# Cross-attention: dividing by the softmax sum after the value product instead of before it, and the expert bias in one row group

## What was changed

The probabilities are no longer divided by their sums before the transposes. TensorE transposes them as they come from the exponential; the value product has the transposed probabilities as its stationary operand and the values (64 columns a head) as its moving one, so its result has tokens on the partitions; VectorE multiplies that 128x256 result by the reciprocal sums (`o`), TensorE transposes it in two pieces, and VectorE copies it out as `oT`. Apart from this, the gates and the down biases are held once: 32 rows instead of 64, and one load of the biases instead of two.

```diff
@@ -1052,7 +1052,7 @@
         ident, before, ones = sb("ident_x", [P, P]), sb("before", [P, P]), sb("ones", [P, P])
         w_out, w_mq = e.w_rows, sb("w_mq", [P, KD, MH * MHD])
         w_mo, rw = sb("w_mo", [P, 2, D]), sb("rw", [P, KD, NE])
-        bdown = sb("bdown", [2 * NE, D // 2])
+        bdown = sb("bdown", [NE, D])
         g_o, g_m, g_e = sb("g_o", [P, KD]), sb("g_m", [P, KD]), sb("g_e", [P, D])
         g_q, rb, iota, ebase = sb("g_q", [P, MHD]), sb("rb", [P, NE]), sb("iota", [P, NE]), sb("ebase", [P, NE])
         eps = sb("eps_x", [P, 1])
@@ -1065,10 +1065,10 @@
         qT = sb("qT_x", [P, 2, P])
         pr, pT = sb("pr_x", [P, MH, N_MEM]), sb("pT_x", [P, 2 * MH, P])
         mx, rs = sb("mx_x", [P, NT, MH]), sb("rs_x", [P, NT, MH])
-        oT = sb("oT_x", [P, 2, P])
+        o, oT = sb("o_x", [P, MH, MHD]), sb("oT_x", [P, 2, P])
         lg, m8, i8, i8f = sb("lg", [P, NT, NE]), sb("m8", [P, NT, 8]), sb("i8", [P, NT, 8], U32), sb("i8f", [P, NT, 8])
         g4, gs, hot, tmp = sb("g4", [P, NT, TOPK]), sb("gs", [P, NT, 2]), sb("hot", [P, TOPK, NE]), sb("tmp", [P, TOPK, NE])
-        mask, gm, gmT, where = sb("mask", [P, NE]), sb("gm", [P, 2, NE]), sb("gmT", [2 * NE, P]), sb("where", [P, NE])
+        mask, gm, gmT, where = sb("mask", [P, NE]), sb("gm", [P, NE]), sb("gmT", [NE, P]), sb("where", [P, NE])
         slf, slot = sb("slf", [P, NT, TOPK]), sb("slot", [P, NT, TOPK], U32)
 
         s_first, s_wmq, s_wmo, s_rest, s_set = sem("x_first"), sem("x_wmq"), sem("x_wmo"), sem("x_rest"), sem("x_set")
@@ -1076,10 +1076,10 @@
         s_h3st = [sem(f"x_h3_stored{i}") for i in range(2)]
         s_x3st = sem("x_x3_stored")
         s_sc, s_dv, s_ak = e.dma_sem("x_scattered"), sem("x_dve"), sem("x_act")
-        m = {n: sem("x_m_" + n) for n in ("yn yT yTd o1 x1 h2 h2T h2Td q qsum qd qT qTd s mx p pn pT pTc O oTd mo x2 h3 h3T h3Td lg gx g4 "
+        m = {n: sem("x_m_" + n) for n in ("yn yT yTd o1 x1 h2 h2T h2Td q qsum qd qT qTd s mx p pT pTc O on oT oTd mo x2 h3 h3T h3Td lg gx g4 "
                                           "msk rk gmT slot bd x3 ssy ss1 qn ss2").split()}
         C = CREDIT
-        N_FIRST, N_REST = 5, 10
+        N_FIRST, N_REST = 5, 9
         DEEP = 4
 
         def tiles_of(t):
@@ -1110,7 +1110,7 @@
                 load(1)
                 sp.dma_start(w_mo[:, :, :], e.w_mo[0].rearrange("(k p) n -> p k n", p=P)).then_inc(s_wmo, 16)
                 for dst, src in ((g_e[:, :], e.g_moe_norm[0].partition_broadcast(P)),
-                                 (rw[:, :, :], e.router_w[0].rearrange("(k p) n -> p k n", p=P)), (bdown[0:NE, :], e.b_down[0][:, 0:D // 2]), (bdown[NE:, :], e.b_down[0][:, D // 2:]),
+                                 (rw[:, :, :], e.router_w[0].rearrange("(k p) n -> p k n", p=P)), (bdown[:, :], e.b_down[0]),
                                  (before[:, :], e.c_before), (ones[:, :], e.c_ones),
                                  (rb[:, :], e.router_b[0].partition_broadcast(P)), (iota[:, :], e.c_iota.partition_broadcast(P)),
                                  (ebase[:, :], e.c_ebase.partition_broadcast(P)),
@@ -1233,10 +1233,6 @@
                         step(dve.reciprocal(sq4[:, b, :], sq4[:, b, :]))
                         step(dve.tensor_tensor(q[:, :, :], q[:, :, :], bcast(sq4[:, b, :].unsqueeze(2), [P, MH, MHD]), ALU.mult))
                         dve.tensor_tensor(q[:, :, :], q[:, :, :], bcast(g_q[:, :].unsqueeze(1), [P, MH, MHD]), ALU.mult).then_inc(m["qd"], 1)
-                    if c is not None:
-                        wait("p", c, MH)
-                        step(dve.reciprocal(rs[:, c, :], rs[:, c, :]))
-                        dve.tensor_tensor(pr[:, :, :], pr[:, :, :], bcast(rs[:, c, :].unsqueeze(2), [P, MH, N_MEM]), ALU.mult).then_inc(m["pn"], 1)
                     if d is not None:
                         wait("lg", d)
                         step(dve.tensor_tensor(lg[:, d, :], ps[:, 7, 0:NE], rb[:, :], ALU.add))
@@ -1250,6 +1246,7 @@
                     if c is not None:
                         wait("pT", c)
                         turned(pT[:, :, :], ps[:, 0:2, :], None).then_inc(m["pTc"], 1)
+                        step(dve.reciprocal(rs[:, c, :], rs[:, c, :]))
                     if b is not None:
                         wait("qT", b)
                         dve.tensor_copy(qT[:, :, :], ps[:, 6, 0:256].rearrange("p (j n) -> p j n", n=P)).then_inc(m["qTd"], 1)
@@ -1259,8 +1256,7 @@
                         step(dve.tensor_scalar(g4[:, d, :], g4[:, d, :], gs[:, d, 1:2], None, ALU.mult))
                         step(dve.tensor_copy(tok[:, d, :, 1:2].bitcast(F32).rearrange("p k o -> p (k o)"), g4[:, d, :]))
                         step(dve.tensor_tensor(tmp[:, :, :], hot[:, :, :], bcast(g4[:, d, :].unsqueeze(2), [P, TOPK, NE]), ALU.mult))
-                        step(dve.tensor_reduce(gm[:, 0, :], tmp[:, :, :].rearrange("p k e -> p e k"), AX.X, ALU.add))
-                        dve.tensor_copy(gm[:, 1, :], gm[:, 0, :]).then_inc(m["msk"], 1)
+                        dve.tensor_reduce(gm[:, :], tmp[:, :, :].rearrange("p k e -> p e k"), AX.X, ALU.add).then_inc(m["msk"], 1)
                     if t + 1 < NT:
                         normed_y(t + 1)
                     if a is not None:
@@ -1269,12 +1265,13 @@
                         dve.tensor_tensor(halves(x[:, a % NX, :]), ps[:, 2:4, :], halves(x[:, a % NX, :]), ALU.add).then_inc(m["x1"], 1)
                     if c is not None:
                         wait("O", c)
-                        dve.tensor_copy(oT[:, :, :], ps[:, 6, 0:256].rearrange("p (j n) -> p j n", n=P)).then_inc(m["oTd"], 1)
+                        dve.tensor_tensor(o[:, :, :], ps[:, 6, 0:256].rearrange("p (h d) -> p h d", d=MHD),
+                                          bcast(rs[:, c, :].unsqueeze(2), [P, MH, MHD]), ALU.mult).then_inc(m["on"], 1)
                     if d is not None:
                         wait("rk", d)
                         step(dve.tensor_tensor(where[:, :], ps[:, 7, 0:NE], e.cnt[:, :], ALU.add))
                         step(dve.tensor_tensor(e.cnt[:, :], e.cnt[:, :], ps[:, 7, NE:2 * NE], ALU.add))
-                        dve.tensor_copy(gmT[:, :], ps[0:2 * NE, 7, 2 * NE:2 * NE + P]).then_inc(m["gmT"], 1)
+                        dve.tensor_copy(gmT[:, :], ps[0:NE, 7, 2 * NE:2 * NE + P]).then_inc(m["gmT"], 1)
                         step(dve.tensor_tensor(where[:, :], where[:, :], ebase[:, :], ALU.add))
                         step(dve.tensor_tensor(tmp[:, :, :], hot[:, :, :], bcast(where[:, :].unsqueeze(1), [P, TOPK, NE]), ALU.mult))
                         step(dve.tensor_reduce(slf[:, d, :], tmp[:, :, :], AX.X, ALU.add))
@@ -1283,6 +1280,9 @@
                         wait("s", b)
                         step(dve.tensor_reduce(mx[:, b, :].rearrange("p (j c) -> p c j", c=2), ps[:, 4:6, :].rearrange("p c (j n) -> p c j n", n=N_MEM), AX.X, ALU.max))
                         dve.tensor_scalar(mx[:, b, :], mx[:, b, :], -1.0, None, ALU.mult).then_inc(m["mx"], 1)
+                    if c is not None:
+                        wait("oT", c)
+                        dve.tensor_copy(oT[:, :, :], ps[:, 6, 0:256].rearrange("p (j n) -> p j n", n=P)).then_inc(m["oTd"], 1)
                     if a is not None:
                         wait("ss1", a)
                         step(dve.reciprocal(s1[:, a:a + 1], s1[:, a:a + 1]))
@@ -1353,7 +1353,7 @@
                             pe.wait_ge(s_rest, C + 16 * N_REST)
                         project(h3T, rw, slice(0, NE), 7).then_inc(m["lg"], 1)
                     if c is not None:
-                        wait("pn", c)
+                        wait("p", c, MH)
                         wait("yTd", t)
                         wait("x2", t - 3)
                         for j in range(2 * MH):
@@ -1370,17 +1370,14 @@
                         wait("pTc", c)
                         wait("qTd", t - 1)
                         wait("oTd", t - 3)
-                        for pair in range(MH // 2):
-                            for k in range(2):
-                                for h in range(2):
-                                    j = 2 * pair + h
-                                    mm = pe.matmul(ps[h * MHD:(h + 1) * MHD, 6, pair * P:(pair + 1) * P], e.vmem[:, k, j, :], pT[:, 2 * j + k, :], start=(k == 0), stop=(k == 1))
+                        for j in range(2 * MH):
+                            mm = pe.matmul(ps[:, 6, (j // 2) * MHD:(j // 2 + 1) * MHD], pT[:, j, :], e.vmem[:, j % 2, j // 2, :], start=(j % 2 == 0), stop=(j % 2 == 1))
                         mm.then_inc(m["O"], 1)
                     if d is not None:
                         wait("msk", d)
                         pe.matmul(ps[:, 7, 0:NE], before[:, :], mask[:, :], start=True, stop=True)
                         pe.matmul(ps[:, 7, NE:2 * NE], ones[:, :], mask[:, :], start=True, stop=True)
```

(10 more changed lines are left out.)

## The computation

```python
def memory_cross_attention(h, mem_n, w_mq, w_mkv, g_mq, g_mk, w_mo):
    q = rms_norm((h @ w_mq).reshape(B, S, MEM_HEADS, MEM_HD), g_mq)   # 4 heads of 64
    ...
    s = jnp.einsum('bqhd,bkhd->bhqk', q, k).astype(jnp.float32) * MEM_HD ** -0.5
    p = jax.nn.softmax(s, axis=-1)
    o = jnp.einsum('bhqk,bkhd->bqhd', p.astype(v.dtype), v).reshape(B, S, MEM_HEADS * MEM_HD)
    return o @ w_mo

def moe_ffn(h, router_w, router_b, w_gate_up, b_gate_up, w_down, b_down):
    ...
    top_logit, top_idx = lax.top_k(logits, TOP_K)      # 4 of 32 experts
    gates = jax.nn.softmax(top_logit, axis=-1)
    ...
        return act @ w_down[e] + b_down[e]             # times the gate, summed over a token's experts
```

## The kernel as it stood

| | |
|---|---|
| time, median of 3 runs | 3139.69 us (3137.65 to 3146.01) |
| profiled execution | 3146.01 us, span 3144.1 us |
| TensorE busy in the span | 2763.8 us (88%) |
| VectorE busy in the span | 1128.8 us (36%) |
| ScalarE busy in the span | 592.6 us (19%) |

### Its profile

One profiled execution on the slowest core, in us unless ns is written; L12 is line 12 of the kernel. 1 busy time (PEld: TensorE's weight loads), 2 busy tenths in 40 slices (PEclk: granted clock), 3 DMA queues, 4 the chain that ended last, 5 costly groups with the idle time before them and its releaser, 6 DMA issues.

```text
span 3144.1 us, 41620 instructions
## 1 busy us (share of the span) xinstructions
PE 2763.8 (88%) x12024; PEld 1369.8 (44%) x12025; DVE 1128.8 (36%) x2933; ACT 592.6 (19%) x1582; POOL 221.7 (7%) x188
## 2 busy tenths in 40 slices
PE   6999599999789954999999899999898999899995
PEld 3555456666455531344444343443333344344332
DVE  2666257767536641222221212221222222122221
ACT  1222155555423410010000000010001000000000
POOL 0000000000001111000000101001010010100110
PEclk9999589999989966999999999999999999899998
DMA  8322563030112118766556867587877676745870
GB/s 293 81 61 63 118 181 79 14 91 15 50 59 74 41 47 310 262 230 257 196 170 208 310 245 255 184 311 242 307 282 260 239 247 238 285 169 177 303 289 14
DMA packets 294805, 570.21 MB, mean 181 GB/s; under 512 B 78894, under 2 KB 117806, under 8 KB 274232
## 3 DMA queue, kind: packets, MB, share of 16 engines
q1 hardware_dynamic: 255853, 530.28, 47.5%
q0 software_dynamic: 21152, 38.52, 5.4%
q10 hardware_dynamic: 17707, 0.22, 0.3%
HBM read 542.67 MB, written 69.88 MB: 195 GB/s over the span
## 4 chain that ended last, share of the span: by engine, by line
PE 51%; issue 3%; DMA 3%; DVE 2%; ACT 1%; ACTq 1%; POOL 0%; POOLq 0%; DVEq 0%; SPq 0%
PE ps L1814 29%; PE ps L1898 17%; PE ps L1910 2%; PE ps L1787 2%; DMA out<-ys_e,dst 2%; DVE gu L1715 1%; PE ps L1792 1%; ACT aT L1633 1%; DMA xg<-d_h,src 1%; DMA wg<-in_w_gate_up 1%; ACT xT_e L1613 0%; DVE gg L1718 0%; ACTq L1526 0%; DMA src<-d_tok 0%; POOL out L1595 0%
## 5 line engine op out<-in xcount | busy, mean ns | idle before, releaser
L1814 PE MATMUL ps<-wg,xT_e 128*64 128x512 f32 (+2 forms) x4032 | 1031.0, 599 | 33.1 <-issue 27.8
L1814 PEld LDWEIGHTS ps<-wg,xT_e 128*64 128x64 f32 (+2 forms) x4032 | 391.4, 146 | 642.3 <-issue 642.3
L1898 PE MATMUL ps<-w_rows,aT 128*128 128x512 f32 x1152 | 538.7, 624 | 41.5 <-issue 24.5
L1715 DVE TENSOR_TENSOR gu<-ps,bias 64x512 f32<-64x512 f32 (+2 forms) x252 | 173.6, 689 | 594.7 <-PE ps L1814 533.0
L1898 PEld LDWEIGHTS ps<-w_rows,aT 128*128 128x128 f32 x1152 | 224.1, 199 | 317.1 <-issue 293.2
L1655 ACT ACTIVATE ss<-gg 128x256 f32<-128x256 f32 x146 | 60.8, 416 | 1286.4 <-issue 704.0
L1759 DVE TENSOR_SCALAR ys_e<-ps,dst 128x1024 f32<-128x1024 f32 x36 | 46.2, 1284 | 633.8 <-PE ps L1898 633.8
L1595 POOL DMA_INDIRECT out<-ys_e,dst x64 | 101.9, 1592 | 1461.0 <-DVE ys_e L1759 965.1
L442 PE MATMUL ps<-w_in,hT_a 128*128 128x430 f32 x512 | 193.5, 530 | 6.3 <-DVE hT_a L345 6.3
L793 PE MATMUL ps<-ident_t,sc 128*128 128x128 f32 x880 | 151.6, 289 | 29.1 <-ACT sc L859 25.6
L859 ACT ACTIVATE sc<-sc,nm 128x640 f32<-128x640 f32 (+15 forms) x256 | 161.5, 633 | 53.3 <-DVE nm L901 53.3
(11 more groups left out here) (292 smaller groups left out, 2423.1 us busy)
## 6 DMA issues: line engine op xcount, KB each, us to landing
wg<-in_w_gate_up SPq DMA_DIRECT2D x128, 2048.0 KB, 9.6
w_rows<-in_w_down SPq DMA_DIRECT2D x128, 1024.0 KB
bias<-in_b_gate_up SPq DMA_DIRECT2D x32, 1024.0 KB
d_bias<-d_rev SPq DMA_DIRECT2D x1, 10368.0 KB, 36.4
w_in<-in_w_in SPq DMA_DIRECT2D x1, 6880.0 KB, 24.9
x_a<-in_x POOLq DMA_DIRECT2D x8, 512.0 KB, 4.0
kn<-d_kn SPq DMA_DIRECT2D x8, 512.0 KB
strip_t<-d_bias SPq DMA_DIRECT2D x8, 512.0 KB
```

The source lines that it names most:

```text
L1715: read = dve.tensor_tensor(gu[part, :], ps[part, BANK[k][j], :], bias[part, cols], ALU.add)
L1814: mm = pe.matmul(ps[g * kind:(g + 1) * kind, BANK[k][j], :], xT[:, kk, t0:t0 + kind], wg[:, j * groups + g, kk, :], start=(kk == 0), stop= ...
L1898: mm = pe.matmul(ps[:, 2 + 2 * b + h, :], aT[:, j, b * P:(b + 1) * P], wd[:, c, j % 2, h * 512:(h + 1) * 512], start=(j == 0), stop=(j == ...
```

## Expected

The prediction took TensorE as the bound of the token-mixing stage. Added work of about 2.2 us a tile makes 17 to 18 us over eight tiles; 3139.7 + 17.5 gives 3157 us, range 3147 to 3167.

## On the chip

Run time went up by 0.65%.

| | before | changed |
|---|---|---|
| time, median of 4 runs each | 3142.5 us | 3162.74 us (3159.75 to 3167.91) |
| ratio | | 1.0065 (95% interval 1.0046 to 1.0086) |
| profiled execution | 3146.01 us, span 3144.1 us | 3161.41 us, span 3159.4 us |

The account below looks back on a forecast made before the run.

Parts of the forecast that it names:

- sum of 2.2 us a tile: Token-mixing stage, each of eight tiles: the four costs added on TensorE, together about 2.2 us.
- TensorE bounds the stage: Steady part of token mixing: TensorE busy for all 20.00 us of the window, VectorE for 13.08; additions paid in full.
- VectorE's relief: Removing the 1.23 us multiplication of the probabilities on VectorE gives nothing in the steady part.
- The half microsecond: Drained last tiles: removing the VectorE multiplication gives perhaps half a microsecond each.
- The wider value product: Output matmuls, per tile: 16 full-width records take 1.87 us like the router projection's, instead of 1.09: +0.78 us.
- the rival: Full-width output matmuls take no longer, copy hidden: 0.9 us a tile, 3147 us; within 0.3% was given 0.15.
- The two transposes: TensorE, per tile: two more transposes, sized by the same pair for q at 0.38 us: +0.3 to 0.38 us.
- The bias without its pairing: Bias matmuls, per tile: four in sequence cost 1.76 us where the paired four take 1.13: +0.63 us.
- The copy of the turned output behind the maximum on VectorE: Per tile: the copy ends some 0.4 us after TensorE could start the output projection: +0.4 us.
- the terms add up: Per tile: +0.78, +0.3 to 0.38, +0.63 and +0.4 us simply sum to about 2.2 us.
- may pay more: Last tiles: may cost more at their lower pace, less what the shorter VectorE chain returns; no size given.

## Review

### Why the prediction was right, and which of its terms were mis-sized

The main cause of the slowdown of 20 us (3142.5 to 3162.74 us, ratio 1.0065, interval 1.0046 to 1.0086): TensorE is all but full in the mixing stage (busy for 30.52 of the 31.06 us of a full iteration before), and the change puts 1.93 us more on its path in each full iteration (31.06 to 32.99 us) and more in the drained ones. Between the first value product and the last slots of the router this makes 254.5 us where it was 234.1. The prediction of 3157 us in a range of 3147 to 3167 named this cause and held the time. It came this near partly by luck, as its errors were of both signs: its sum of 2.2 us a tile was too high for the full iterations (1.93) and too low for the last ones, and the time before, 3139.7 us when it was made, is 3142.5 with a fourth run.

**That TensorE bounds the stage, and VectorE's relief is worth nothing.** Right. In a full iteration of the changed kernel TensorE is busy for 32.37 of 32.99 us. The window that the prediction rests on, busy for all of its 20.00 us, misses a gap of 0.5 us that stands in every full iteration of both kernels, where TensorE waits for an addition on VectorE. With the division of the probabilities put back on VectorE, on top of the new order, the stretch took 254.4 us against 254.5. The half microsecond that the prediction allowed for it in each of the drained iterations, the last ones, in which no new tile enters, was not there. Only once did TensorE wait for the division in the kernel before, 0.38 us in the seventh tile; with the division put back it did not, as the router projection ahead took longer there (2.92 us against 1.97).

**The wider value product, predicted at +0.78 us.** The stretch from its start to the router's next matmul grew from 1.03 us (1055.49 to 1056.52) to 1.73 (1029.54 to 1031.27): +0.70. The row that ends it in the kernel before:

```profile
1056.52 0.41 PE L1381 MATMUL ps<-mask,before 128*128 128x32 f32 x2
```

The prediction took the size from the router projection, which also has 16 records, and that held: 16 records with a weight load of 128x128 each take the same, whether 32 columns stream (1.87 us) or 64 (1.89 us). So the rival, that the wider form takes no longer because it streams 64 columns instead of 128, did not come true. What streams is halved; what is loaded is doubled; and the two heads no longer share the array. Which of the last two costs how much, no run tells apart.

The Trainium skill has advice for this shape on the page "TensorEngine Tiling (Array Packing)", section Performance Considerations: where the moving side has only 64 columns, swap stationary and moving operand and tile by columns. The kernel before had that form and the change undoes it; the trace agrees, 1.03 us against 1.73. The Trainium skill, on the page "TensorE: Matmul & The Clock Gate", section LDWEIGHTS (loading the stationary operand), has the load's time as the stationary columns over 1.2, in ns, whatever the rows. For 128 columns that is an estimate of 107 ns, and the trace agrees at the full granted clock: the records follow each other by 108 ns (1.73 us over 16). At a granted clock of 0.50 it does not: the same 16 records took 3.44 us to the next matmul, 215 ns each, and the measurement decides.

**The two transposes, predicted at +0.3 to 0.38 us.** Right: +0.37 (1032.95 to 1033.32).

**The bias without its pairing, predicted at +0.63 us.** Mis-sized: +0.85. With the bias alone made single in the kernel before, a full iteration took 31.91 us instead of 31.06, and the total rose to 3148.43 us, ratio 1.0028 (1.0018 to 1.0039). The four records take 1.91 us from their start to that of the next matmul, not the 1.76 that four records of 0.44 us make; that size came from the longest projection, whose 16 records of 512 columns take 7.03 us.

**The copy of the turned output behind the maximum on VectorE, predicted at +0.4 us in each tile.** Mis-sized. In full iterations it costs 0.14 us beyond the bias: with the copy moved ahead of the maximum a full iteration took 32.85 us instead of 32.99. Beside a paired bias its place costs 1.01 us (33.00 against 31.99). In the first iteration, which has no bias to hide it, TensorE waited 1.49 us for it. As the bias is longer and the wait shorter than forecast, their sum, +1.00 us (from the start of the bias to that of the output projection, 1.06 to 2.06 us), is close to the forecast 1.03. That is luck: two misses that cancel.

**That the terms add up over the parts of the change.** They don't. The division after the value product alone, with the bias left in pairs, costs 17.8 us from the first value product to the last slots (251.9 us); the bias alone 8.7 (242.8 us); both 20.4. With the new softmax in place the paired bias returns nothing in a full iteration (33.00 us against 32.99), as TensorE then stands idle 0.94 us for the copy. Only with the copy moved ahead as well is the gain there (31.99 us a full iteration, 244.0 us in all, total 3153.86 us).

**The drained iterations, left open as "may pay more".** They paid 3.9 and 3.2 us against the 2.2 of the sum, and the stretch before them, in which the drain begins, 2.9. The stage so lost 20.4 us and not 17.5, which is half of the 5.7 us by which the time lies above 3157; the other half is the time before (3142.5 us for 3139.7). Once the tiles run out TensorE has gaps, and its granted clock falls to 0.50, that is 1.2 of 2.4 GHz, in both kernels. The windows of the changed kernel show where (length; PE, PEld, DVE, ACT, POOL busy; then the granted clock):

```profile
1108.00:1112.00 4.00, 4.00 (x23) 3.43 (x22) 2.14 (x4) 1.11 (x2) 0.00 (x0) 1.00 0.14 56
1112.00:1116.00 4.00, 2.31 (x17) 2.20 (x15) 2.64 (x6) 1.58 (x2) 0.00 (x0) 0.84 0.52 206
1116.00:1120.00 4.00, 2.78 (x13) 2.37 (x13) 3.06 (x11) 0.39 (x2) 0.00 (x0) 0.50 0.00 0
```

In that part the added records take about twice as long. The eighth tile's value product and bias, in the kernel before and then in the changed one:

```profile
1136.78 1.98 PE L1377 MATMUL ps<-pT_x,vmem 128*64 128x128 f32 x16 [1.39 <-DVE pT_x L1206]
...
1140.78 2.08 PE L1398 MATMUL ps<-bdown,gmT 32*128 32x512 f32 x4 [0.82 <-DVE gmT L1277]
```

```profile
1152.59 3.67 PE L1374 MATMUL ps<-vmem,pT_x 128*128 128x64 f32 x16 [1.39 <-DVE pT_x L1206]
...
1158.09 3.78 PE L1399 MATMUL ps<-bdown,gmT 32*128 32x512 f32 x4 [0.39 <-DVE gmT L1274]
```

The two differences, 1.69 and 1.70 us, make the 3.2 us of this iteration with 0.2 us given back by waits; the two transposes, 0.63 us there, fall into the wait for the gates, which shrank from 0.82 to 0.39.

### What to carry to other kernels

Before work is moved from one engine to another, ask which is full in that stage: here a 1.23 us multiplication came off an engine that had time for it, and 1.93 us went onto one that had almost none. When operands are swapped, count weight loads and shared halves of the array, not the columns that stream alone: here 64 streaming columns in place of 128 took 0.70 us more. And costs that hold up the same instruction need not add: in a full iteration undoing the bias alone showed nothing (33.00 against 32.99 us) until the copy was out of the way (31.99), so an experiment has to take them away together as well as singly.

### What the runs showed that was not expected

Four bias records in sequence, of 512 columns on 32 rows, took 1.91 us up to the next matmul's start, where four records of the longest projection, of 512 columns on 128 rows, make 1.76 (0.44 each); what the 0.15 us are, no run here tells. The time ahead of the first value product of the stage came out between 68.2 and 71.5 us in kernels that change little or nothing there, and the time behind the experts' first matmul between 1917 and 1927 us, so a total alone could not have told effects of 3 us apart; the stretches of the trace did.
